# Neighbourhood attention: the second score pass of each head on 64 partitions instead of 128

## What was changed

The keys of odd heads are stored with their high part on partitions 64 to 127 and their low part on 0 to 63; even heads stay as they were. The first matmul of a head (the query's high part) still uses all 128 partitions. The second (the query's low part) uses only the 64 partitions with the keys' high part, so the product of the two low parts is left out. The heads of a unit go in pairs: both first matmuls, then both second ones, the even head's on partitions 0 to 63 and the odd head's on 64 to 127. The wait for the pair's banks is taken once, ahead of the pair.

```diff
                     for part in range(2):
                         sp.dma_start(kT_d.rearrange("d (j x) t -> d j x t", x=2)
-                                     [part * NHD:(part + 1) * NHD, :, odd, tokens],
+                                     [(part ^ odd) * NHD:((part ^ odd) + 1) * NHD, :, odd, tokens],
                                      k_parts[rows, part].bitcast(F32)).then_inc(qk_stored, 16)
...
-            for h in range(GH):
-                at_least(pe, biased_made, STEPS * b + GH * (u - 1) + h + 1)
-                keys = k_strip[u // COLS % 2][:, h, :].rearrange("p (r w) -> p r w", w=W)
-                k0, width, rows = K0[u % COLS], WIDTH[KIND[u % COLS]], ER if edge else KR
+            k0, width, rows = K0[u % COLS], WIDTH[KIND[u % COLS]], ER if edge else KR
+            for pair in range(GH // 2):
+                at_least(pe, biased_made, STEPS * b + GH * (u - 1) + 2 * pair + 2)
                 for part in range(2):
-                    last = nc.tensor.matmul(s_banks[h][:, 0:rows * width], q_block[:, u % 2, part, h, :],
-                                            keys[:, 0:rows, k0:k0 + width], start=(part == 0), stop=(part == 1))
-                last.then_inc(scored, 1)
+                    for i in range(2):
+                        h = 2 * pair + i
+                        used = slice(0, P) if part == 0 else slice(i * NHD, (i + 1) * NHD)
+                        keys = k_strip[u // COLS % 2][used, h, :].rearrange("p (r w) -> p r w", w=W)
+                        last = nc.tensor.matmul(s_banks[h][:, 0:rows * width], q_block[used, u % 2, part, h, :],
+                                                keys[:, 0:rows, k0:k0 + width], start=(part == 0), stop=(part == 1))
+                        if part == 1:
+                            last.then_inc(scored, 1)
```

## What the kernel has to compute

```python
qa = rms_norm(to_heads(qa, NA_HEADS), na_q_gain) * (NA_HEAD_DIM ** -0.5)   # 8 heads of 64
ka = rms_norm(to_heads(ka, NA_HEADS), na_k_gain)
...
# per grid row r, 4 column blocks of 16 queries see 8 rows x 32 columns of keys
s = jnp.einsum('bhnqd,bhrnkd->bhnqrk', q_b, k_blk).astype(jnp.float32)
s = s + bias[None]                                   # learned bias, -inf outside the window
p = jax.nn.softmax(s.reshape(B, H, n_blk, NA_QBLK, kh * NA_KBLK), axis=-1).reshape(s.shape)
o = jnp.einsum('bhnqrk,bhrnkd->bhnqd', p.astype(v.dtype), v_blk)
```

## The kernel as it stood

| what | value |
|---|---|
| median of 3 runs | 3115.77 us (3115.21 to 3117.71) |
| the profiled execution's own time | 3119.01 us |
| its span | 3117.2 us |
| TensorE matmuls busy, whole span | 3063.3 us (98%) |
| TensorE's mean granted clock | 0.991 of full speed |
| stretch 2200 to 2300 us, in the attention stage: matmuls / VectorE / ScalarE / GpSimd busy | 98.46 / 60.65 / 66.52 / 31.96 us |
| the same stretch: granted clock, DMA share, GB/s | 1.00, 0.77, 223 |
| score matmuls' first and last start | 2092.0 and 2578.3 us |

### Profiler output for the unedited kernel

One profiled execution on the slowest core, in us unless ns is written; L12 is line 12 of the kernel. 1 busy time (PEld: TensorE's weight loads), 2 busy tenths in 40 slices (PEclk: granted clock), 3 DMA queues, 4 the chain that ended last, 5 costly groups with the idle time before them and its releaser, 6 DMA issues.

```text
span 3117.2 us, 49473 instructions
## 1 busy us (share of the span) xinstructions
PE 3063.3 (98%) x16480; PEld 2600.1 (83%) x16480; DVE 1459.4 (47%) x3181; ACT 862.3 (28%) x1832; POOL 577.2 (19%) x633
## 2 busy tenths in 40 slices
PE   7999999999999999999999999999999999999999
PEld 3888888888886888888888888889999988888887
DVE  4334333343334433333333333335666666777775
ACT  3232232222322211111111111125675672111111
POOL 1111111111111540000000000002333332333331
PEclk9999999999999999999999999999999999999999
DMA  7444445444446842122222212248688665555553
GB/s 281 151 143 160 147 138 167 141 137 159 144 145 250 303 136 78 72 83 80 82 77 83 83 70 79 80 154 238 185 258 251 208 202 184 202 202 202 202 202 142
DMA packets 208757, 491.04 MB, mean 158 GB/s; under 512 B 23275, under 2 KB 85739, under 8 KB 204165
## 3 DMA queue, kind: packets, MB, share of 16 engines
q1 hardware_dynamic: 199255, 462.64, 44.6%
q0 software_dynamic: 9424, 27.43, 2.7%
HBM read 306.83 MB, written 191.00 MB: 160 GB/s over the span
## 4 chain that ended last, share of the span: by engine, by line
PE 64%; issue 1%; ACT 1%; DVE 1%; DMA 1%; SPq 0%; POOL 0%; ACTq 0%; DVEq 0%
PE proj L329 27%; PE t_bank L1761 7%; PE o_bank L1512 7%; PE s_bank L1761 4%; PE o_bank L1761 4%; PE t_bank L1498 3%; PE s_bank L1488 3%; PE r_kv L1068 2%; PE s_bank L1751 1%; PE r_so L1078 1%; PE r_so L1077 1%; PE r_so L1055 1%; PE s_bank L1743 1%; PE r_qkT L1047 1%; DMA bias_table<-tables_d 1%
## 5 line engine op out<-in xcount | busy, mean ns | idle before, releaser
L329 PE MATMUL proj<-w_att_hi,a_h_hi 128*128 128x512 f32 x2560 | 1024.3, 400 | 13.1 <-DVE a_h_lo L430 7.1
L329 PE MATMUL proj<-w_att_hi,a_h_lo 128*128 128x512 f32 x2560 | 1001.9, 391 | 0.0
L329 PE MATMUL proj<-w_att_lo,a_h_hi 128*128 128x512 f32 x2560 | 1000.2, 391 | 0.0
L329 PEld LDWEIGHTS proj<-w_att_hi,a_h_hi 128*128 128x128 f32 x2560 | 483.2, 189 | 106.9 <-DVE a_h_lo L430 7.4
L329 PEld LDWEIGHTS proj<-w_att_hi,a_h_lo 128*128 128x128 f32 x2560 | 482.0, 188 | 102.9
L329 PEld LDWEIGHTS proj<-w_att_lo,a_h_hi 128*128 128x128 f32 x2560 | 483.4, 189 | 92.5
L1512 PE MATMUL o_bank<-v_strip,probs_T 120*128 120x64 f32 (+2 forms) x2112 | 278.9, 273 | 12.8 <-ACT probs_T L1353 11.1
L1512 PEld LDWEIGHTS o_bank<-v_strip,probs_T 120*128 120x128 f32 (+2 forms) x2112 | 266.3, 193 | 27.3 <-ACT probs_T L1353 16.0
L1307 POOL CAST q_block<-q_strip 128x512 fp32r<-128x512 f32 x80 | 49.6, 620 | 1270.0 <-DMA q_strip<-q_d 950.5
L1345 ACT ACTIVATE probs<-biased,neg_max 128x360 f32<-128x360 f32 (+3 forms) x320 | 218.4, 684 | 90.8 <-DVE neg_max L1400 87.9
L561 POOL TENSOR_TENSOR qk_stat<-qk_stat,minus_half 128x8 f32<-128x8 f32 x80 | 131.3, 1642 | 526.0 <-DVE qk_stat L655 526.0
(11 more groups left out here) (155 smaller groups left out, 4260.0 us busy)
## 6 DMA issues: line engine op xcount, KB each, us to landing
k_strip<-kT_d SPq DMA_DIRECT2D x12, 1920.0 KB, 11.3
a_x<-in_x SPq DMA_DIRECT2D x40, 512.0 KB, 4.4
a_xT<-in_xT SPq DMA_DIRECT2D x40, 512.0 KB, 5.2
h_d<-a_h_hi SPq DMA_DIRECT2D x40, 512.0 KB, 2.7
h_d<-a_h_lo SPq DMA_DIRECT2D x40, 512.0 KB, 3.5
kT_d<-k_parts SPq DMA_DIRECT2D x80, 256.0 KB, 3.5
q_strip<-q_d SPq DMA_DIRECT2D x40, 512.0 KB, 6.7
o_x<-in_x SPq DMA_DIRECT2D x40, 512.0 KB, 4.4
```

The source lines that it names most:

```text
L329: last = self.nc.tensor.matmul(bank, h[:, par, k, :], w[:, n, k, :], start=(k == 0 and j == 0), stop=(k == KB - 1 and j == 2))
```

## Measured

Change in run time: +1.9%.

The change made the kernel slower: 3182.51 us (median of 4 runs, 3152.69 to 3183.77) against 3116.23 us for the kernel before on the same occasions, a ratio of 1.0189 with a 95% interval of 1.0157 to 1.0221, some 66 us. Three of the runs lie at 3182 to 3184 us with a mean granted clock of 0.978 or 0.979, one at 3152.69 us with 0.989; the kernel before has 0.991. The profiled execution is one of the three: 3182.36 us, a span of 3180.6 us. Both halves of the loss, the longer work and the lower clock, are in its trace.

The account below looks back on a forecast made before the run. The prediction took TensorE as the attention stage's limit: 30 us saved side by side gives 3086 us, full emptying cost of 51 us gives 3137, a third of it 3103; weighed, 3094 us, range 3083 to 3133.

Parts of the forecast that it names:

- TensorE limits the attention stage, so score time gained or lost reaches the end.: Attention stage: TensorE busy nearly all the time, value matmuls wait 12.8 us in all; score time changes should reach the end.
- Half the partitions gain nothing by themselves; a gain needs the two neighbours to run side by side, and would be 30 us.: Attention scores, 121 us: same columns streamed; only neighbouring half-height matmuls running concurrently remove two of eight slots, 30 us, giving 3086 us.
- The later scores of the first head cost at most a few us.: Attention units: first head's scores come one slot later; VectorE's later wait can absorb it, at most a few us.
- Entering and leaving half height empties TensorE, up to 0.16 us a change, 51 us in all, 3137 us; one chance in five.: Attention scores, strongest way to slower: 320 height changes at 0.16 us cost 51 us against 30 saved; full price one in five.
- most of the gain as kept: Final weighing for the attention scores: between full gain, 3086 us, and full emptying price, 3137 us, it chose 3094 us.

## Afterwards

### Why the prediction was wrong

The main cause: each change of TensorE between matmuls on 128 partitions (full height) and on 64 (half height) delayed its next starts by 0.20 us beyond the usual pitch, and the new kernel has four such changes in each of 80 units. 320 x 0.20 us is 64 us, against the 30 us that running side by side saves. This alone is some 36 us: the one run with nearly the clock of the kernel before (0.989 against 0.991) took 3152.69 us. The other 30 us are a lower granted clock. With both passes put back to full height, and order, waits and key layout left as changed, the kernel took 3118.16 us, level with the kernel before on that chip (3116.33).

Point by point:

- *TensorE limits the attention stage, so score time gained or lost reaches the end.* Right for the inner units. VectorE, which takes the scores up, waited 25 us longer for them (29.5 against 4.1), without making TensorE wait longer. In the edge units of 384 keys TensorE also waits for ScalarE, and with both half-height matmuls of a pair on the same partitions such a unit grew by 0.13 us only, though two slots of 0.19 were lost: they filled a wait of 0.2.
- *Half the partitions gain nothing by themselves; a gain needs the two neighbours to run side by side, and would be 30 us.* Right, and shown: with both halves on the same partitions the eight score matmuls of an inner unit took longer by two of their slots (a slot is one such matmul, start to start), 0.44 us at 480 columns and 0.34 at 360. The Trainium skill (TensorE: Matmul & The Clock Gate, Part 3) says that such matmuls run concurrently; the trace agrees, with two matmuls of 486 ns in 0.49 us on opposite halves, and in 0.71 us on the same half.
- *The later scores of the first head cost at most a few us.* Right: with order, wait and key layout changed and both passes at full height, the time moved by 1.8 us, inside the noise.
- *Entering and leaving half height empties TensorE, up to 0.16 us a change, 51 us in all, 3137 us; one chance in five.* The mechanism was named and its size was near, 0.20 us in place of 0.16. The step that failed is the price put into the forecast: it took most of the gain as kept, on no row. The forecast of 3094 us leaves 8 of the 30 us for 320 changes, 0.025 us each, and its range ended at 3133 us, below its own full price of 3137; measured were 0.20 us each. With half the changes and the same matmuls the loss shrank to 11 us (3127.39 against 3116.33 us), with half height in the inner units alone to 21 us (3137.0), so the price is paid at each change and in full. The Trainium skill (TensorEngine Tiling (Array Packing), Key Properties) states that changing the tiling mode drains TensorE; the trace agrees, by gaps in the weight loads at the changes, 0.23 to 0.35 us in a 480-column unit. The delay at each change is measured; that the engine empties is read from these gaps.
- *The clock.* The sum had no term for it. In the traced run the granted clock stayed at 1.2 GHz for about 100 us at the end of the attention stage, where it had recovered within some 7 us before; two more of the four runs have the same mean clock. The kernel's own runs put a price on that: 3182 to 3184 us at a mean clock of 0.978 or 0.979, 3152.69 us at 0.989, so 30 of the 66 us. It goes with half height and four changes a unit in the edge units: with those units at full height four runs kept 0.990 to 0.993, with two changes a unit six runs kept 0.988 to 0.992, although the one of these that was traced had a stretch of 34 us at 1.2 GHz. What keeps the clock down there was not isolated.

A weighing from the rows at hand would have gone the other way, though no row priced a change. The tail by which the last matmul of a group outlasts the next start, 0.16 us, was measured; a pair gains one slot of 0.14 to 0.23 us, and pays two changes. The gain could only have survived if a change cost clearly less than that tail, under 0.07 to 0.12 us.

### What to carry to other kernels

Half-height matmuls on opposite partitions do overlap, but count the changes of height, not only the slots saved: a pair between full-height ones saves one slot and pays two changes of 0.20 us, so it loses at up to 480 columns. With two pairs in a run the score groups about break even (0.04 us won at 480 columns, 0.07 lost at 360), and the kernel still ended 11 us behind; longer runs were not tried. And where the time grew, look at the granted clock's row before the loss is put down to one cause: here nearly half of it was clock.

### What the runs showed of the hardware that was not expected

- The cost of a change hardly depends on the columns: 0.20 us at 480 and at 360 columns. It is charged in both directions: with both halves of a pair on the same partitions, the first loads of the stretches of a 360-column unit start 0.53 us (entering half height), 0.52 (leaving) and 0.53 (entering) apart, where two matmuls take 0.35 without a change. Part of it falls on the matmul behind the first at the new height, as the 0.10 us by which the value groups are longer shows.
- 120-partition and 96-partition matmuls between 128-partition ones pay nothing of the kind: in the full-height kernels the value groups take 0.84 us for eight on 120 partitions and 0.62 us for six on 96, from start to the next group's start, the same pitch.
- After a fall to 1.2 GHz in the attention stage the clock came back within 7 us wherever the units had full height. With half height it took from about 3 us to about 100, although the records show TensorE busy throughout: about 100 us with four changes in each edge unit, 34 us at one fall and 3 at the next with two, and in the inner units from 2100 us on about 7 us in the changed kernel (0.52 and 0.80 in two windows of 5 us, then 1.00) but 20 us with both halves on the same partitions (0.53, three windows at 0.50, then 0.92). Each of these was seen in one trace. The fall does not come in each run: in that last kernel's trace the clock kept 1.00 from 2200 to 2600 us.
